# Encoder layer on eight cores: A, gated-attention and attention stages joined without gates, with expert weights moved in shorter runs

**Profiler page.** The page is one execution under the profiler, slowest core; times in us unless marked ns, Lnnn a source line. Parts: engine busy times, 40 slices in busy tenths (PEclk is TensorE's granted clock), DMA queues, the critical chain, the costliest instruction groups (busy, mean ns, idle before and its releaser), DMA issues.

```text
span 1552.0 us, 31378 instructions; the slowest of 8 cores (1527.6 to 1552.0 us)
## 1 busy us (share of the span) xinstructions
PE 1136.5 (73%) x10083; PEld 745.6 (48%) x10204; DVE 783.1 (50%) x1492; ACT 624.7 (40%) x1421; POOL 615.8 (40%) x658
## 2 busy tenths in 40 slices
PE   2969999998847467766993499788878987889300
PEld 1535555555424345543672366565556555556200
DVE  1435776676445477885346534332333333333278
ACT  2546766676556589664340011111111111111033
POOL 1224555554334347764235334335335333332100
PEclk9989999999955599887995699899999999999755
DMA  9676555558688746956862189999999999999798
GB/s 194 149 145 143 141 143 140 142 136 162 126 179 185 193 83 116 172 95 215 267 201 106 44 182 174 244 224 207 207 226 228 180 233 225 189 222 198 267 300 348
DMA packets 89114, 284.46 MB, mean 183 GB/s; under 512 B 24016, under 2 KB 58064, under 8 KB 80636
## 3 DMA queue, kind: packets, MB, share of 16 engines
q0 software_dynamic: 31712, 172.57, 55.8%
q1 hardware_dynamic: 57244, 109.88, 22.3%
HBM read 539.76 MB, written 114.82 MB: 422 GB/s over the span
## 4 chain that ended last, share of the span: by engine, by line
PE 40%; DMA 28%; issue 10%; DVE 8%; ACT 6%; POOL 3%; SPq 2%; another core or an unknown queue 1%; POOLq 1%; ACTq 0%; DVEq 0%
DMA YT<-arena 15%; PE p_pf L456 9%; PE p_pf L1806 5%; PE p_pf L1818 3%; PE p_pf L476 3%; DMA out<-arena 3%; DMA arena<-w_in 2%; PE p_pf L1856 2%; PE p_pf L497 2%; PE p_pf L1829 2%; PE p_pb L1371 2%; PE p_pb L1198 2%; PE p_pf L1360 2%; DMA arena<-KS 1%; PE p_pf L1362 1%
## 5 line engine op out<-in xcount | busy, mean ns | idle before, releaser
L456 PE MATMUL p_pf<-arena 128*128 128x512 bf16 x976 | 229.6, 383 | 13.1 <-DMA arena<-w_in 8.8
L1806 PE MATMUL p_pf<-arena 128*128 128x192 bf16 x2048 | 192.6, 254 | 53.6 <-DVE arena L1934 49.7
L1806 PEld LDWEIGHTS p_pf<-arena 128*128 128x128 bf16 x2048 | 182.2, 101 | 66.0 <-issue 57.5
L1893 ACT ACTIVATE arena<-p_pf 128x192 f32<-128x192 f32 x128 | 42.3, 331 | 315.6 <-PE p_pf L1806 218.2
L456 PEld LDWEIGHTS p_pf<-arena 128*128 128x128 bf16 x1024 | 97.2, 99 | 114.8 <-issue 13.2
L1713 POOL DMA_INDIRECT arena<-ew,arena x30 | 31.1, 1036 | 258.6 <-PE p_pf L1856 247.5
L1250 ACT ACTIVATE arena<-p_pf,arena 128x1024 bf16<-128x1024 f32 x96 | 105.2, 1114 | 30.1 <-PE p_pf L1167 29.3
L1934 DVE TENSOR_TENSOR arena<-arena,p_pf 128x192 bf16<-128x192 f32 x128 | 43.9, 352 | 143.3 <-ACT arena L1893 107.6
L1263 POOL TENSOR_TENSOR arena<-arena 128x512 bf16<-128x512 bf16 x74 | 90.4, 1223 | 57.1 <-ACT arena L1250 55.8
L1818 PE MATMUL p_pf<-arena 128*128 128x512 bf16 x450 | 108.6, 396 | 3.6 <-issue 1.3
L1961 DVE COPY arena<-p_pf 128x512 f32<-128x512 f32 x60 | 39.8, 689 | 124.2 <-DMA YT<-arena 114.0
(11 more groups left out here) (264 smaller groups left out, 2441.8 us busy)
## 6 DMA issues: line engine op xcount, KB each, us to landing
arena<-ew POOLq DMA_DIRECT2D x20, 3072.0 KB
WS<-ew POOLq DMA_DIRECT2D x48, 768.0 KB, 8.7
arena<-WS POOLq DMA_DIRECT2D x12, 3072.0 KB
arena<-xw SPq DMA_DIRECT2D x48, 512.0 KB, 5.1
arena<-YT SPq DMA_DIRECT2D x16, 1024.0 KB, 10.4
H<-arena SPq DMA_DIRECT2D x16, 512.0 KB, 5.4
arena<-H SPq DMA_DIRECT2D x16, 512.0 KB
out<-arena SPq DMA_DIRECT2D x16, 512.0 KB, 9.2
```

What stands on the lines that cost most here:

```text
L456: ins = e.matmul(t[:, 0:c1 - c0], lhsT=xnT[i % 2][:, c, :], rhs=wtile[c0][:, c, :], start=(c == 0), stop=(c == 7))
L1806: ins = e.matmul(pf[u % 3][:, t * 256:t * 256 + CAP], lhsT=w[:, c, fc * 128:(fc + 1) * 128], rhs=xT[ex % 2][:, c, :], start=(c == 0), stop ...
```

**Old kernel.**

| what | before |
|---|---|
| time, median of 3 runs | 1565.17 us (1560.09 to 1594.98) |
| the profiled execution's own time | 1553.57 us |
| its span, slowest core | 1552.0 us |
| TensorE, VectorE, ScalarE, GpSimd busy | 73%, 50%, 40%, 40% |
| GpSimd's queue q0 | 31712 packets, 172.57 MB, 55.8% of 16 engines |
| SyncE's queue q1 | 57244 packets, 109.88 MB, 22.3% |
| last TensorE work of A, first of G, first scores of B | 423.3, 435.0, 544.2 us |
| M | 878 to 1468 us |
| casts to WS | 48 of 768 KB, 8.7 us each to landing |
| share of the chain that ended last | PE 40%, DMA 28%, of that YT<-arena 15% |

**Reference program.**

```python
u = _rmsnorm(h, norm1_w[l]);  proj = u @ w_in[l]
gq, gk, gv, gg, glf, glb, aq, ak, av = jnp.split(proj, split_at, axis=-1)
gla_out = _gla_mixer(...)          # o = _rmsnorm(o, norm_w) * jax.nn.silu(gate)
att_out = _dilated_mixer(aq, ak, av)                  # windows (128, 1), (512, 4), (2048, 16)
h = h + jnp.concatenate([gla_out, att_out], axis=-1) @ w_out[l]
u = _rmsnorm(h, norm2_w[l])
h = h + _hier_moe(u, ...)          # 32 experts, top 2 of 8 in one group
#   expert_block: (silu(xblk @ w_gate[eid]) * (xblk @ w_up[eid])) @ w_down[eid]
return _rmsnorm(h, final_norm_w)
```

**Modification.** Six things are done. The two gates around G are gone, with semaphores in their place, and the loads of the first four gate, value and (two) key tiles are issued from step 28 of A. The sigmoid by Exp, Ln, Exp and two products becomes one Silu and one product, with eight buffers. Key and query loads have four buffers, and the value load of 17 blocks goes in four parts instead of one. The maximum for the softmax shift is worked out inside G, not at B's start. Each cast to WS covers a quarter of the columns of all 128 rows, in runs of 1024 elements, and 27, 5 and 16 of them stand in A, G and B (27, 7 and 14 before). Each direct expert load becomes two DMAs of every other 2048 elements.

```diff
-    CAST_G = (1, 3, 5, 8, 10, 12, 14)
-    CAST_B = tuple(range(2, 44, 3))
+    CAST_G = (2, 5, 8, 11, 13)
+    CAST_B = tuple(range(1, 48, 3))
...
         def cast(e, m, done):
-            k, r = m // 4, m % 4 * 32
-            e.dma_start(out=WS[k, r:r + 32, :], in_=ew[PRE[k], r:r + 32, :]).then_inc(done, 16)
+            k, q = m // 4, m % 4
+            part = lambda t: t.rearrange("p (a q n) -> p a q n", q=4, n=1024)[:, :, q, :]
+            e.dma_start(out=part(WS[k]), in_=part(ew[PRE[k]])).then_inc(done, 16)
...
+                if n == 28:                                   # in sp_A
+                    for b in range(2):
+                        e.wait_ge(st_gvg[b], 32 * (NTO // 2))
+                    for k in range(4):
+                        load_g(e, k)
+                        load_v(e, k)
+                    for b in range(2):
+                        e.wait_ge(st_kvs[b], 32 * 12)
+                    load_kq(e, 0)
+                    load_kq(e, 1)
...
+        V1_PARTS = ((0, 5), (5, 9), (9, 13), (13, 17))
+        def sp_V1(e, i):
+            k0, k1 = V1_PARTS[i]
+            e.dma_start(out=vall[:, k0:k1, :], in_=VS[960 + k0 * 128:960 + k1 * 128, :].rearrange("(k p) c -> p k c", p=128)).then_inc(ld_v[0], 16)
...
+        def load_g(e, k):
+            io = tile_of(k)
+            if k > 3:
+                e.wait_ge(a_sig, k - 3)
+            e.dma_start(out=gb4[k % 4], in_=GG[io * 128:(io + 1) * 128, :]).then_inc(ld_gb[k % 4], 16)
+        def load_v(e, k):
+            io = tile_of(k)
+            if k > 3:
+                e.wait_ge(p_o, k - 3)
+            e.dma_start(out=vb4[k % 4], in_=GV[io * 128:(io + 1) * 128, :]).then_inc(ld_vb[k % 4], 16)
+        def load_kq(e, t):
+            if t > 3:
+                e.wait_ge(p_t, TR["kq", t - 4] + 1)
+            src = KS[...] if t < NTW // 2 else QS[...]
+            e.dma_start(out=kq[t % 4], in_=src.rearrange("(a p) c -> p a c", p=128)).then_inc(ld_kq[t % 4], 16)
...
-                e.activation(out=s, in_=gb4[k % 4], func=AF.Exp, scale=-1.0).then_inc(a_sig, 1)
-                e.activation(out=s, in_=s, func=AF.Ln, bias=onec, scale=1.0).then_inc(a_sig, 1)
-                e.activation(out=s, in_=s, func=AF.Exp, scale=-1.0).then_inc(a_sig, 1)
+                e.activation(out=sgg[k % NSG], in_=gb4[k % 4], func=AF.Silu).then_inc(a_sig, 1)
...
-                e.tensor_tensor(out=ggn, in0=gb4[k % 4], in1=gnbc, op=ALU.mult).then_inc(pl_sg, 1)
-                e.tensor_tensor(out=sgg[k % 3], in0=ggn, in1=sgg[k % 3], op=ALU.mult).then_inc(pl_sg, 1)
+                e.tensor_tensor(out=sgg[k % NSG], in0=sgg[k % NSG], in1=gnbc, op=ALU.mult).then_inc(pl_sg, 1)
...
         def load_expert(e, ex):
             b = ex % NBUF
-            e.dma_start(out=wall[b], in_=WS[PRE.index(ex)] if ex in PRE else ew[ex]).then_inc(ld_w[b], 16)
+            src = WS[PRE.index(ex)] if ex in PRE else ew[ex]
+            for q in range(2):
+                part = lambda t: t.rearrange("p (a q n) -> p a q n", q=2, n=2048)[:, :, q, :]
+                e.dma_start(out=part(wall[b]), in_=part(src)).then_inc(ld_w[b], 16)
...
         def tensor_program(e):                                # the other engines alike
             pe_A(e)
-            gate(e, "pe", 1)
             pe_G(e)
-            gate(e, "pe", 2)
             pe_B(e)
             pe_C(e)
```

More of the change, by code:

```diff
@@ L108, in build_program @@
     W0 = NCOL - 3 * 6144
+    GTOP = NCOL - 3136
     es = ExitStack()
@@ L190, in build_program @@
         nrm = sb("nrm", [128, 16])
+        assert AR.off <= GTOP
         AR.off = M1
+        NSG = 8
+        sgg = [sb("sgg%d" % i, [128, 512]) for i in range(NSG)]
+        AR.off = GTOP
         vb4 = [sb("vb4%d" % i, [128, 512], BF16) for i in range(4)]
         gb4 = [sb("gb4%d" % i, [128, 512], BF16) for i in range(4)]
-        sgg = [sb("sgg%d" % i, [128, 512]) for i in range(3)]
-        ggn = sb("ggn", [128, 512])
+        kq = [sb("kq%d" % i, [128, 2, 512], BF16) for i in range(2)]
+        oms = [sb("oms%d" % i, [128, 4]) for i in range(2)]
+        nm2 = sb("nm2", [128, 2])
+        m2 = sb("m2", [2, 2])
+        m1 = sb("m1", [1, 4])
         AR.off = MC + 512 + 2048
@@ L215, in build_program @@
         AR.off = VE
-        kq = [sb("kq%d" % i, [128, 2, 512], BF16) for i in range(3)]
+        kq += [sb("kq%d" % i, [128, 2, 512], BF16) for i in range(2, 4)]
+        AR.off = VE + NP * 256
         mgA = sb("mgA", [128, 8, 4, 128], BF16)
[L220 to L223, removed]
         VX = AR.off
         mixb = [sb("mixb%d" % i, [128, 512], BF16) for i in range(3)]
+        assert AR.off <= GTOP
         AR.off = MC + 512
@@ L846, in sp_A @@
             for b in range(2):
-                e.wait_ge(st_gvg[b], 32 * (NTO // 2))
                 e.wait_ge(st_qs[b], 16 * (NTO // 2))
                 e.wait_ge(st_kvs[b], 32 * (NTW // 2))
-        ld_vg = [sem("ld_vg%d" % i) for i in range(4)]
+        ld_vb, ld_gb = [sem("ld_vb%d" % i) for i in range(4)], [sem("ld_gb%d" % i) for i in range(4)]
         p_o, a_ms, a_sig, pl_sg, d_mix = sem("p_o"), sem("a_ms"), sem("a_sig"), sem("pl_sg"), sem("d_mix")
         NPAIR = (NTW + NTO) // 2
-        ld_kq, ld_v = [sem("ld_kq%d" % i) for i in range(3)], [sem("ld_v%d" % i) for i in range(4)]
+        ld_kq, ld_v = [sem("ld_kq%d" % i) for i in range(4)], [sem("ld_v%d" % i) for i in range(4)]
         p_t, d_kq, a_mgT = sem("p_t"), sem("d_kq"), sem("a_mgT")
@@ L872, in build_program @@
                 TRFREE.append((a_mgT, k - 1))
-        def sp_V1(e):
-            e.dma_start(out=vall[:, 0:17, :], in_=VS[960:960 + 17 * 128, :].rearrange("(k p) c -> p k c", p=128)).then_inc(ld_v[0], 16)
+        V1_PARTS = ((0, 5), (5, 9), (9, 13), (13, 17))
+        def sp_V1(e, i):
+            k0, k1 = V1_PARTS[i]
+            e.dma_start(out=vall[:, k0:k1, :], in_=VS[960 + k0 * 128:960 + k1 * 128, :].rearrange("(k p) c -> p k c", p=128)).then_inc(ld_v[0], 16)
         def sp_V4(e):
@@ L884, in sp_V4 @@
                             in_=VS.rearrange("(n d) c -> d n c", d=4)[r, 192:832, :].rearrange("(k p) c -> p k c", p=128)).then_inc(ld_v[1], 16)
-        def sp_G(e):
[L887 to L902, removed]
+        SIL_AT = (0, 8)
@@ new lines, in build_program @@
+        SIL_OF = {SIL_AT[i]: range(SIL_AT[i], SIL_AT[i + 1] if i + 1 < len(SIL_AT) else NTO) for i in range(len(SIL_AT))}
+        V1_AT = (3, 6, 9, 12)
+        G_AT = [[] for _ in range(NTO)]
+        for x in range(8, NTO):
+            b0 = max(b for b in SIL_AT if b <= x - 4)
+            G_AT[b0 if b0 > 0 else x - 8].append(x)
+        def load_g(e, k):
[3 more added lines that the diff above has]
+            e.dma_start(out=gb4[k % 4], in_=GG[io * 128:(io + 1) * 128, :]).then_inc(ld_gb[k % 4], 16)
@@ new lines, in load_v @@
+        def load_v(e, k):
[6 more added lines that the diff above has]
+                e.wait_ge(p_t, TR["kq", t - 4] + 1)
+            src = KS[t * 256:(t + 1) * 256, :] if t < NTW // 2 else QS[(t - NTW // 2) * 256:(t - NTW // 2 + 1) * 256, :]
+            e.dma_start(out=kq[t % 4], in_=src.rearrange("(a p) c -> p a c", p=128)).then_inc(ld_kq[t % 4], 16)
@@ L903, in sp_G @@
+        def sp_G(e):
+            e.wait_ge(p_u, len(FREE))
+            e.wait_ge(d_nmax, R0[NTW])
+            load_kq(e, 2)
+            load_kq(e, 3)
+            for k in range(4, 8):
+                load_g(e, k)
             for k in range(NTO):
                 for t in pairs_in(k):
-                    if t + 3 < NPAIR:
-                        e.wait_ge(p_t, TR["kq", t] + 1)
-                        load_kq(t + 3)
+                    if t + 4 < NPAIR:
+                        load_kq(e, t + 4)
@@ L908, in sp_G @@
                 if k + 4 < NTO:
[L909 to L914, removed]
+                    load_v(e, k + 4)
+                for x in G_AT[k]:
+                    load_g(e, x)
+                if k in V1_AT:
+                    sp_V1(e, V1_AT.index(k))
             sp_V4(e)
@@ L921, in bank @@
                 return pb[i % 2]
+            e.wait_ge(d_nc, 1)
+            e.transpose(out=pf[4][0:2, 0:128], in_=nm2, identity=cm[:, 0, :]).then_inc(p_nc, 1)
+            e.wait_ge(d_nc, 2)
+            e.transpose(out=pf[5][0:1, 0:2], in_=m2[:, 0:1], identity=cm[0:2, 0, 0:2]).then_inc(p_nc, 1)
             for k in range(NTO + 2):
+                if k == 1:
+                    e.wait_ge(d_nc, 5)
+                    e.matmul(pf[4][:, 0:1], lhsT=cm[0:1, 3, :], rhs=m1[:, 3:4], start=True, stop=True).then_inc(p_nc, 1)
+                if k == 2:
+                    e.wait_ge(d_nc, 6)
                 if k < NTO:
                     io, b = tile_of(k), k % 4
-                    e.wait_ge(ld_vg[b], 32 * (k // 4 + 1))
+                    e.wait_ge(ld_vb[b], 16 * (k // 4 + 1))
                     if k > 2:
@@ L940, in pe_G @@
                     for t in pairs_in(k):
-                        e.wait_ge(ld_kq[t % 3], 16 * (t // 3 + 1))
```

(103 more changed lines are left out.)

**Estimate beforehand.** Stages G and M were taken to be bound by DMA loads. From 1565 us, 38 gained in G and 5 in A and B, with 3 lost in M, gave 1525 us, range 1498 to 1562.

**After the run.** Change in run time: +0.77%.

The changed kernel takes 1575.32 us (median of 22 runs, 1563.68 to 1623.96) against 1566.55 us before (22 runs, 1558.88 to 1619.67). The ratio is 1.0077, 95% interval 1.0055 to 1.0099: slower by 12 us, where 40 us less were forecast.

A forecast was written before the change was run, and what follows sets the result against it.

The forecast's parts named there:

- G falls from 121 to 83 us, 38 us gained: Stretch from A's last TensorE work to B's first scores: forecast at 83 us instead of 121, 38 us less.
- 14 MB at 178 to 215 GB/s: Bytes of G: about 10.5 MB of tiles and values plus five casts of 0.77 MB, taking 67 to 80 us.
- Most of the 44 us of waits for loads go, and part of the 11.7 us before G's first matmul: Stage G and just ahead of it: where the 38 us were to come from, less the waits that remain.
- Two MB are loaded early: Ahead of G: 2 MB loaded early, leaving about 10.5 MB of tiles and values to load in G.
- Short casts let small loads pass sooner, 5 us gained in A and B: Stages A and B: short casts should let SyncE's small loads pass sooner, 5 us more gained.
- 3 us lost in M from more packets: Stage M: same bytes and queue order, six runs per row; if part of the packet cost shows, 3 us lost.
- The strongest way to the other side: Packet cost in full: about 40 us lost in M, 15 in A and B, only 25 won in G, 1595 us.
- the estimate of 30 ns for each KB packet: Extra time per KB packet, from per-engine rates of about 22 GB/s in F and 13.6 in G.
- an argument on fairness between queues: Stages A and B: the expectation that SyncE's small loads pass sooner beside short casts, 5 us gained.

**Why the prediction was wrong: it priced the shorter stage G and not what short runs and early loads take.**

The kernel got 0.8% slower because the casts and the expert loads, cut into short runs, cost more than the joining of the stages gained. With the casts and the expert loads put back to whole rows, and nothing else, the changed kernel took 0.9919 (0.9867 to 0.9971) of the time before; with them short it takes 1.0077 (1.0055 to 1.0099). The kernel before with the short runs alone took 1.0107 (1.0052 to 1.0163). So the short runs cost 1.1 to 1.6%, 17 to 25 us, and the joining of the stages gains 0.8%, 13 us. It would gain more if ten early loads had not lengthened stage A: with these issued later and the runs still short, the kernel took 1.0000 (0.9957 to 1.0043). 1525 us were forecast, 40 less than before, and 1575 were measured.

- *G falls from 121 to 83 us, 38 us gained.* The direction was right, the size was not: G fell from 119.9 to 101.7 us in the mean over the cores. The bytes were counted too low. The sum put 14 MB at 178 to 215 GB/s; on core 0 the stretch moved 18.1 MB, which at these rates take 84 to 102 us. It moved them at a mean of 173 GB/s, where before it had moved 21.8 MB at 181: the time went down with the bytes, 1.5 MB of early loads (not 2) and two casts of 0.77 MB, and the rate did not go up. Joined stages can load faster: in the mean over the cores the rate was 182 GB/s before, 179 with the change, 188 with the casts in whole rows, and 205 with all runs in whole rows and the early loads behind A's last store. Some 5 us of the miss are the short casts again: with the casts in whole rows the stretch took 96.6 us.
- *Most of the 44 us of waits for loads go, and part of the 11.7 us before G's first matmul.* Most of them stayed. On core 0 the chain still stood 38 us on loads in G, and a key load that had taken 23.14 us behind the one large value load took 20.83 us with no value load in front of it. With SyncE's issuing of loads counted in, 56 us of the chain became 40 in the mean over the cores. The 12 us ahead of G's first matmul stayed, at 13: VectorE was at work there for 10.65 us, much of it on eight steps of the scan that G's first matmul needs. Before, the gate had kept VectorE idle for only 1.87 us ahead of these steps:

```profile
427.79 6.60 DVE L1022 SCALAR_TENSOR_TENSOR arena<-arena 128x128 f32<-128x128 f32 x16 [1.87 <-POOLq L331]
```

- *Two MB are loaded early*, at no price in the sum. This was a step that was missing. Ten loads issued in A's step 28 stood in SyncE's queue ahead of A's own store, which landed after 23.48 us, and A's tail grew from 77.6 to 92.8 us. With the same loads issued behind A's last store the tail was 80.5 us, what follows it grew by only 2.5, and the ratio was 1.0000 (0.9957 to 1.0043). So the early loads took 12 us from A and gave 2.5 to G; with all runs in whole rows they gave it nothing (99.3 us with them, 97.0 without).
- *Short casts let small loads pass sooner, 5 us gained in A and B.* The wrong sign. With short runs in the kernel before, the same bytes took 1.29 times the engine time in A and the median key store landed in 4.8 us instead of 3.5. In the changed kernel B with the wait for w_out took 175.2 us, and 167.1 with the casts in whole rows. The Trainium skill has a rule that reads like this step, on page "DMA: Bandwidth & Descriptors", section "Queues, rings and completion order": a DMA engine goes round its queues by whole packets. The trace shows no gain from it here: the small stores landed later (4.8 us against 3.5), beside casts that took more engine time for the same bytes.
- *3 us lost in M from more packets.* The direction held, and the size too, as far as single profiles can say. Three pairs of kernels differ in M by the cut of the expert loads alone, and M grew from 573.2 to 576.1 us, from 580.7 to 585.5 and from 581.7 to 582.8. The timed runs point to more: taking the loads back after the casts moved the ratio from 0.9997 to 0.9919, 12 us, with intervals that touch. Beside short casts it gave no usable ratio, so the share of the loads is argued from pairs and not settled. M in the changed kernel is 9.6 us longer than before, and 7 to 8 of these are there with whole rows too and have no cause shown.
- *The strongest way to the other side: packet cost in full, 40 us in M and 15 in A and B, 1595 us.* Packet cost was the mechanism that decided, with the places exchanged. M, where the estimate of 30 ns for each KB packet made 40 us, lost 1 to 5 us in the three pairs; the casts, priced at 15 us there (for GpSimd's work on longer descriptor lists, where the issue of a cast grew by 0.07 us only) and at a gain in the sum, cost 0.8% of the time (1.0077 to 0.9997). The error of the sum was to let an argument on fairness between queues, for which no row of the trace stood, turn the cost of short casts into a gain. The chance of 0.31 for a time within 2% covered the outcome; the range, whose upper end was 1562 us, did not.

What stays open: which of the missing gates, the added buffers, the value load in parts and the one-pass sigmoid shortened G, as no run took one of them back alone; how much of the tail's 12 us reaches the end once the runs are long too (0.9879, 0.9785 to 0.9973, against 0.9919). Whether a cast in short runs is slow for the length of its runs or for the 128 rows that it touches instead of 32: both were changed together. And why B's granted clock falls. Its mean over the cores is 0.90 in the kernels whose DMA engines are 63 to 69% busy in B, 0.89 and 0.88 at 71 and 74% (the changed kernel with all runs whole; the kernel before with short runs), and 0.86 to 0.87 at 81 to 85%, the change among them. The clock goes with the load of the DMA engines and with the length of B; that one causes the other was not shown.

**What to carry to other kernels.**

Read the share of engine time of a DMA queue beside its MB: where a change keeps the bytes and multiplies the packets, take the share per MB as the price in engine time, and let every small transfer on the same engines pay it too. A stage pays it where it waits for a transfer: here A paid nothing up to tile 23, and M 1 to 5 of some 18 us. A load that is issued early is not free: it goes into the same queue as the stores that the running stage waits for, so find the last store that frees a buffer and put the early loads behind it. Count the bytes of a stage from the trace's own totals before putting a rate on them. And before counting a gate as a gain, look at whether any engine was working behind it on something that the next stage needs.

**What the runs showed of the hardware that was not expected.**

- Cutting DRAM-to-DRAM casts of 768 KB from runs of 24 KB written to runs of 2 KB raised the median time to landing from 8.7 to 11.1 us. In A, with the kernel before and its short-run variant, 9544 more packets took 43 us more of all 16 engines' time (49.8% of 380 less 37.9% of 386), 72 ns for each. The Trainium skill, page "DMA: Bandwidth & Descriptors", section "Specifications", gives 512 B as the smallest transfer for the line rate; these runs lie four times above it and still cost more, so here the measurement decides.
- In M the share of GpSimd's queue went from 92.5% of 590 to 96.2% of 586 us on core 0 with 18463 more packets, 18 us more of all 16 engines' time and 16 ns for each: loads in runs of 4 KB into the cores' memory paid far less for a packet than the casts did. The stage itself grew by less than the engine time did, 1 to 5 us where only the loads were cut.
- A DMA queue that a stage stores through is a queue for its loads too: a 128 KB key store issued behind ten loads of 1.5 MB in all, an input tile and a value store landed after 23.48 us. With these loads issued later, A's key stores over the same stretch took 2.8 to 11.1 us on that core.

These are the two answers on M, before and then after:

```profile
q0 software_dynamic: 26132, 116.21, 92.5%
```
```profile
q0 software_dynamic: 44595, 115.53, 96.2%
```
